# Gated MLP on eight cores: native float32 for every second up group, one convolution a group, paired down products

### What is the reference?

```python
h_res = h_res + mixed @ w_out[l]

h = rmsnorm(h_res, norm2_g[l])
up = causal_dwconv(h @ w_up[l], ffn_conv_w[l])
u_gate, u_val = jnp.split(up, 2, axis=-1)
h_res = h_res + (jax.nn.silu(u_gate) * u_val) @ w_down[l]
```

### Which lines change?

Units of odd up groups are no longer split: they are used as they are, in float32, with 128 x 128 tiles of the weights stationary and the activations moving (66 columns), so that the group comes out with channels on partitions and needs no transpose. For that the norm is also computed for all partitions, and normed activations `h2_n` are stored. The split units are numbered anew; three of four go to VectorE, the fourth to GpSimd. The convolution is done for a whole group in five operations instead of twelve, and the SiLU, the gate product and the split of the result once a group too. The high and the low part of the down activations lie side by side (128 columns), so that one matmul with the high weights and one with the low weights take the place of three; the two halves of the 128 output partitions are added at the end.

```diff
-ON_POOL = [m for m in range(len(MLP)) if m % 2]
-ON_VECTOR = [m for m in range(len(MLP)) if m not in ON_POOL]
+SPLIT_MLP = [m for m, (kind, n) in enumerate(MLP) if kind == "down" or n // GROUP_UNITS % 2 == 0]
+SPLIT_NO = {m: i for i, m in enumerate(SPLIT_MLP)}
+ON_POOL = SPLIT_MLP[GROUP_UNITS - 1::GROUP_UNITS]
+ON_VECTOR = [m for m in SPLIT_MLP if m not in ON_POOL]
...
# TensorE
+            def up_native(m, g, i):
+                wait_loaded(pe, MLP[m])
+                pe.wait_ge(sem("n2_rooted"), 5)
+                if g >= 2:
+                    pe.wait_ge(sem("ff_conv"), (g - 1) * CONV_STEPS)
+                for kk in range(KD // GROUP_UNITS):
+                    k = i * KD // GROUP_UNITS + kk
+                    for j in range(GROUP // P):
+                        mm = nc.tensor.matmul(ps[:, 2 + g % 2, j * OWN:(j + 1) * OWN],
+                                              unit_tile(MLP[m], kk * GROUP // P + j), h2_n[:, k, :],
+                                              start=(k == 0 and j == 0),
+                                              stop=(k == KD - 1 and j == GROUP // P - 1))
+                return mm
...
+                for k in range(KD):
+                    mm = nc.tensor.matmul(ps[:, 7, 0:OWN], ones[:], own_sq[:, k, :], start=(k == 0), stop=(k == KD - 1))
...
-                    pe.wait_ge(sem("ff_u_lo"), n + 1)
+                    pe.wait_ge(sem("ff_u_lo"), n // GROUP_BLOCKS + 1)
+                    both = ff_u_parts[:, n, :, :].rearrange("p s t -> p (s t)")
                     for part in range(2):
-                        mm = mlp_products(ps[0:OUT_TOKENS, 4 + part, :], m, (ff_u_hi[:, n, :], ff_u_lo[:, n, :]),
-                                          part * GROUP, n == 0, n == FF_BLOCKS - 1)
+                        cols = slice(part * GROUP, (part + 1) * GROUP)
+                        nc.tensor.matmul(ps[:, 4 + part, :], both, mlp_hi[:, SPLIT_NO[m] % MLP_SLOTS, cols],
+                                         start=(n == 0), stop=False)
+                        mm = nc.tensor.matmul(ps[:, 4 + part, :], both, mlp_lo[:, SPLIT_NO[m] % MLP_SLOTS, cols],
+                                              start=False, stop=(n == FF_BLOCKS - 1))
...
# ScalarE
-            for m in range(MLP_SLOTS):
+            for m in SPLIT_MLP[0:MLP_SLOTS]:
                 split_high(m)
...
# VectorE; twelve operations of 64 columns before
+            def convolve(g):
+                blocks = 2 * GROUP_BLOCKS
+                src = ps[:, 2 + g % 2, 0:blocks * OWN].rearrange("p (q t) -> p q t", t=OWN)
...
+                for i in range(FFN_TAPS):
+                    one = taps[:, :, i:i + 1].broadcast_to([P, blocks, OUT_TOKENS])
+                    if i:
...
+                        nc.vector.tensor_tensor(ff_tap[:], src[:, :, i:i + OUT_TOKENS], one, ALU.mult
+                                                ).then_inc(sem("ff_conv"), 1)
...
+                        nc.vector.tensor_tensor(total, total, ff_tap[:], ALU.add).then_inc(sem("ff_conv"), 1)
+                    else:
+                        nc.vector.tensor_tensor(total, src[:, :, 0:OUT_TOKENS], one, ALU.mult
+                                                ).then_inc(sem("ff_conv"), 1)
...
+                if i == 1 and 1 <= g <= GROUPS:
+                    if g % 2:
+                        dve.wait_ge(sem("up_turned"), g // 2 + 1)
+                    else:
+                        dve.wait_ge(sem("kv_done"), len(KV) + g * GROUP_UNITS)
+                    convolve(g - 1)
...
+                if SPLIT_NO.get(m, len(MLP)) + MLP_SLOTS < len(SPLIT_MLP):
+                    split_mlp(SPLIT_MLP[SPLIT_NO[m] + MLP_SLOTS])
             dve.wait_ge(sem("kv_done"), len(KV) + len(MLP))
-            nc.vector.tensor_copy(y_out[:, 1, :], ps[0:OUT_TOKENS, 5, :]).then_inc(sem("y_ready1"), 1)
+            nc.vector.tensor_copy(y_low[:, 1, :], ps[OUT_TOKENS:P, 5, :]).then_inc(sem("y_low1"), 1)
+            for part in range(2):
+                dve.wait_ge(sem(f"y_low{part}"), 1)
+                nc.vector.tensor_tensor(y_out[:, part, :], ps[0:OUT_TOKENS, 4 + part, :], y_low[:, part, :], ALU.add
+                                        ).then_inc(sem(f"y_ready{part}"), 1)
```

More of the change, by code:

```diff
@@ L320, in build_trunk @@
         r_norm2 = sb(ctx, "r_norm2", [OWN, 1])
-        ff_conv = sb(ctx, "ff_conv", [P, 4, 2, OUT_TOKENS])
-        ff_silu = sb(ctx, "ff_silu", [P, 4, OUT_TOKENS])
+        ff_conv = sb(ctx, "ff_conv", [P, 2, 2 * GROUP_BLOCKS, OUT_TOKENS])
+        ff_tap = sb(ctx, "ff_tap", [P, 2 * GROUP_BLOCKS, OUT_TOKENS])
+        ff_silu = sb(ctx, "ff_silu", [P, 2, GROUP_BLOCKS, OUT_TOKENS])
         h2_hi = sb(ctx, "h2_hi", [P, KD, OWN], F32R)
         h2_lo = sb(ctx, "h2_lo", [P, KD, OWN], F32R)
+        h2_n = sb(ctx, "h2_n", [P, KD, OWN])
+        r_rows = sb(ctx, "r_rows", [P, OWN])
         mlp_hi = sb(ctx, "mlp_hi", [P, MLP_SLOTS, UNIT], F32R)
@@ L327, in build_trunk @@
         y_out = sb(ctx, "y_out", [OUT_TOKENS, 2, D // 2])
+        y_low = sb(ctx, "y_low", [OUT_TOKENS, 2, D // 2])
         ff_u = sb(ctx, "ff_u", [P, FF_BLOCKS, OUT_TOKENS])
-        ff_u_hi = sb(ctx, "ff_u_hi", [P, FF_BLOCKS, OUT_TOKENS], F32R)
-        ff_u_lo = sb(ctx, "ff_u_lo", [P, FF_BLOCKS, OUT_TOKENS], F32R)
+        ff_u_parts = sb(ctx, "ff_u_parts", [P, FF_BLOCKS, 2, OUT_TOKENS], F32R)
         mlp_lo = sb(ctx, "mlp_lo", [P, MLP_SLOTS, UNIT], F32R)
@@ L398, in build_trunk, with group_blocks @@
         UNIT_USED = sem("unit_used")
-        def blocks_of_group(g):
-            return range(g * GROUP_BLOCKS, (g + 1) * GROUP_BLOCKS) if 0 <= g < GROUPS else ()
+        def group_blocks(g):
+            return slice(g * GROUP_BLOCKS, (g + 1) * GROUP_BLOCKS)
+        CONV_STEPS = 2 * FFN_TAPS - 1
         def wait_low(engine, m):
-            if m in ON_POOL:
+            if m not in SPLIT_NO:
+                engine.wait_ge(sem("kv_done"), len(KV) + m + 1)
+            elif m in ON_POOL:
                 engine.wait_ge(sem("w_lo"), len(KV) + ON_POOL.index(m) + 1)
@@ L474, in split_low @@
         def split_low(engine, ops, m):
-            engine.wait_ge(sem("w_hi"), len(KV) + m + 1)
+            slot = SPLIT_NO[m] % MLP_SLOTS
+            engine.wait_ge(sem("w_hi"), len(KV) + SPLIT_NO[m] + 1)
             place, i = PLACE[MLP[m]]
-            return ops.tensor_tensor(mlp_lo[:, m % MLP_SLOTS, :], UNIT_PLACES[place][:, i * UNIT:(i + 1) * UNIT],
-                                     mlp_hi[:, m % MLP_SLOTS, :].bitcast(F32), ALU.subtract)
+            return ops.tensor_tensor(mlp_lo[:, slot, :], UNIT_PLACES[place][:, i * UNIT:(i + 1) * UNIT],
+                                     mlp_hi[:, slot, :].bitcast(F32), ALU.subtract)
         @block.sync
@@ L540, in _ @@
             pool.dma_start(sel_raw[:], selects).then_inc(sem("selects_loaded"), 16)
-            nc.gpsimd.memset(v_tok[64:TP, :, :], 0.0).then_inc(sem("v_tok_zeroed"), 1)
-            pool.wait_ge(sem("v_tok_zeroed"), 1)
+            nc.gpsimd.memset(v_tok[64:TP, :, :], 0.0).then_inc(sem("pool_start"), 1)
+            pool.wait_ge(sem("pool_start"), 1)
             for rows in (n_hl, g_hl, b_hl):
-                nc.gpsimd.memset(rows[2 * R_GRP:P, :].bitcast(F32), 0.0).then_inc(sem("rows_zeroed"), 1)
-            pool.wait_ge(sem("rows_zeroed"), 3)
+                nc.gpsimd.memset(rows[2 * R_GRP:P, :].bitcast(F32), 0.0).then_inc(sem("pool_start"), 1)
+            pool.wait_ge(sem("pool_start"), 4)
             def solve_after(j):
@@ L691, in spread @@
             def spread(select, rows):
-                pe.wait_ge(sem("rows_zeroed"), 3)
+                pe.wait_ge(sem("pool_start"), 4)
                 for half in range(2):
@@ L977, in mlp_products @@
                 hi, lo = x
-                w_hi_at, w_lo_at = (w[:, m % MLP_SLOTS, at:at + GROUP] for w in (mlp_hi, mlp_lo))
+                w_hi_at, w_lo_at = (w[:, SPLIT_NO[m] % MLP_SLOTS, at:at + GROUP] for w in (mlp_hi, mlp_lo))
                 nc.tensor.matmul(out, hi, w_hi_at, start=first, stop=False)
@@ L983, in turn_up @@
             def turn_up(g):
-                pe.wait_ge(sem("up_taken"), g + 1)
+                pe.wait_ge(sem("up_taken"), g // 2 + 1)
                 if g >= 2:
-                    pe.wait_ge(sem("ff_v"), (g - 1) * GROUP_BLOCKS * FFN_TAPS)
+                    pe.wait_ge(sem("ff_conv"), (g - 1) * CONV_STEPS)
                 for j in range(GROUP // P):
-                    mm = nc.tensor.transpose(ps[:, 2 + g % 2, j * OWN:(j + 1) * OWN], up_tok[:, g % 2, j * P:(j + 1) * P],
+                    mm = nc.tensor.transpose(ps[:, 2 + g % 2, j * OWN:(j + 1) * OWN], up_tok[:, g // 2 % 2, j * P:(j + 1) * P],
                                              const("ident", OWN, OWN))
@@ L999, in second_norm @@
                 mm.then_inc(sem("n2_sum"), 1)
+                for k in range(KD):
+                    mm = nc.tensor.matmul(ps[:, 7, 0:OWN], ones[:], own_sq[:, k, :], start=(k == 0), stop=(k == KD - 1))
+                mm.then_inc(sem("n2_sum"), 1)
```

(106 more changed lines are left out.)

### What did one profiled run look like?

How to read it: one execution, slowest core, us unless ns; L and a number is a source line. 1 busy time by engine, 2 the same in 40 slices (tenths; PEclk the granted TensorE clock), 3 DMA queues, 4 the chain that set the end, 5 groups by cost and what they waited for, 6 DMA issues and landing times.

```text
span 581.0 us, 9630 instructions; the slowest of 8 cores (571.8 to 581.0 us)
## 1 busy us (share of the span) xinstructions
PE 503.2 (87%) x3900; PEld 443.9 (76%) x3900; DVE 399.8 (69%) x665; ACT 222.3 (38%) x365; POOL 198.6 (34%) x141
## 2 busy tenths in 40 slices
PE   0399998998999989999669799999998997788986
PEld 0299997998989989999547688999898754444543
DVE  2865896883177766679977442599406399999995
ACT  3554415332543424421013312111221585756651
POOL 1742221313112212239870020000013395565674
PEclk9999999999989999999877855799898998988989
DMA  8906342544433434434000640300498999978200
GB/s 227 306 3 180 111 142 87 135 120 135 133 122 109 147 88 148 127 107 146 11 8 27 190 134 20 127 2 1 146 324 287 296 333 329 320 240 252 117 0 19
DMA packets 32160, 83.59 MB, mean 144 GB/s; under 512 B 12067, under 2 KB 12067, under 8 KB 32117
## 3 DMA queue, kind: packets, MB, share of 16 engines
q1 hardware_dynamic: 26072, 80.55, 44.0%
q10 hardware_dynamic: 5693, 1.15, 1.1%
q0 software_dynamic: 352, 1.28, 0.8%
HBM read 81.62 MB, written 1.36 MB: 143 GB/s over the span
## 4 chain that ended last, share of the span: by engine, by line
PE 43%; DVE 41%; issue 6%; ACT 5%; DMA 4%; ACTq 0%; SPq 0%; DVEq 0%; POOLq 0%
PE ps L597 11%; DVE mlp_lo L478 7%; PE ps L947 7%; DVE conv_out L1479 5%; PE ps L646 4%; DVE ff_conv L1791 4%; DVE ff_u_lo L1811 3%; DVE tanh_out L445 2%; PE ps L878 2%; DVE conv_out L449 2%; PE ps L902 2%; PE ps L851 2%; PE ps L860 2%; DVE ff_conv L1788 2%; PE ps L913 2%
## 5 line engine op out<-in xcount | busy, mean ns | idle before, releaser
L552 POOL TENSOR_TENSOR w_lo<-ring,w_hi 128x1024 fp32r<-128x1024 f32 x24 | 59.0, 2461 | 154.2 <-ACT w_hi L1039 154.0
L597 PE MATMUL ps<-h_hi,w_hi 128*128 128x264 f32 x384 | 83.0, 298 | 4.1 <-POOL w_lo L552 4.1
L597 PE MATMUL ps<-h_lo,w_hi 128*128 128x264 f32 x384 | 78.8, 287 | 0.0
L597 PE MATMUL ps<-h_hi,w_lo 128*128 128x264 f32 x384 | 78.8, 287 | 0.0
L646 PE MATMUL ps<-h_own,ring 128*128 128x66 f32 (+1 forms) x576 | 68.1, 272 | 0.0
L646 PEld LDWEIGHTS ps<-h_own,ring 128*128 128x128 f32 x576 | 67.3, 192 | 0.0
L597 PEld LDWEIGHTS ps<-h_hi,w_hi 128*128 128x128 f32 x384 | 61.3, 192 | 5.3 <-POOL w_lo L552 4.4
L478 POOL TENSOR_TENSOR mlp_lo<-ring,mlp_hi 128x1024 fp32r<-128x1024 f32 x10 | 25.7, 2569 | 103.8 <-ACT mlp_hi L1299 103.8
L597 PEld LDWEIGHTS ps<-h_lo,w_hi 128*128 128x128 f32 x384 | 60.3, 190 | 0.0
L597 PEld LDWEIGHTS ps<-h_hi,w_lo 128*128 128x128 f32 x384 | 60.3, 191 | 0.0
L1479 DVE SCALAR_TENSOR_TENSOR conv_out<-conv_in,prm,conv_out 128x528 f32<-128x528 f32 x48 | 47.7, 994 | 1.5
(11 more groups left out here) (278 smaller groups left out, 1090.1 us busy)
## 6 DMA issues: line engine op xcount, KB each, us to landing
ring<-in_w_units SPq DMA_DIRECT2D x86, 512.0 KB, 5.3
late<-in_w_units SPq DMA_DIRECT2D x8, 2048.0 KB, 10.6
m_mem<-in_w_units SPq DMA_DIRECT2D x4, 2048.0 KB, 10.0
v_mem<-in_w_units SPq DMA_DIRECT2D x4, 1536.0 KB, 10.7
x_in<-in_x_t SPq DMA_DIRECT2D x4, 528.0 KB, 8.9
x_t_blocks<-tri_solved SPq DMA_DIRECT2D x6, 96.0 KB, 3.8
sel_raw<-in_selects POOLq DMA_DIRECT2D x1, 512.0 KB, 10.8
small_raw<-in_w_small SPq DMA_DIRECT2D x1, 384.0 KB, 11.4
```

The source lines that it names most:

```text
L552: nc.gpsimd.tensor_tensor(w_lo[:, u % 2, :], ring[:, slot, :], w_hi[:, u % 2, :].bitcast(F32), ALU.subtract).then_inc(sem("w_lo"), 1)
L597: mm = nc.tensor.matmul(out[:, half, :], a(s, k), x[:, k, half * HL:(half + 1) * HL], start=start and n == 0, stop=stop and n == 2)
```

### What were the times without the change?

| | |
|---|---|
| time, median of 3 | 582.04 us (581.59 to 582.23) |
| profiled execution, its own time | 582.9 us |
| its span, slowest core | 581.0 us |
| busy, whole span | PE 503.2 us, DVE 399.8, ACT 222.3, POOL 198.6 |
| busy, 400 to 581 us | PE 156.65 us, DVE 134.07, ACT 89.62, POOL 85.53 |
| DMA, 430 to 581 us | 33.78 MB, mean 224 GB/s |

### What was predicted before the run?

It took the stage before to wait mostly for low parts of the weights. Up groups end at 535 us, 27 us of down products give 562 us, the tail a span of 567 us, plus 1 us: 568 us, range 558 to 577.

### Did it help?

New time over old: 1.0332, so slower.

With the change the kernel takes 601.21 us (median of 4, 599.44 to 602.14) against 581.82 us before on the same chip: ratio 1.0332, 95% interval 1.0301 to 1.0364. It is slower by 3.3%, and the forecast of 568 us missed on the wrong side.

A forecast was written before the change was run, and what follows sets the result against it.

The forecast's parts named there:

- waiting for low parts of the weights: Stage from first up product to last output copy, 122.7 us: TensorE needs less, the rest is mostly this waiting.
- a native group costs 7.5 us of TensorE: Up groups left in float32, five of eleven: 7.5 us of TensorE each, against 5.5 + 0.5 before.
- 3 us are enough for the clock and all waits in the up groups: Up groups: an allowance of 3 us for clock and waits, added to an end near 532 us without waits.
- The up groups were to end near 535 us: End of the up groups: near 532 us if TensorE never waits, 535 us with 3 us allowed.
- the price of a native product: Native float32 matmul: 0.25 us at 96 columns from the output projection, 0.24 us at 66 by busy time over count.
- that sum: TensorE in the up groups: split groups 36 us, native 37.5 us, norms 3 us, ending near 532 us without waits.
- the down stage takes 27 us: Down products after the up groups: sixteen units split meanwhile, 14.5 us on VectorE then 10.8 us on GpSimd; 27 us taken.
- the tail is 4.7 us: End of the kernel after the down stage: was 4 us and gains an addition of 0.7 us.
- The way to slower that was named: Native matmuls don't overlap, 272 ns a record; five groups take 87 us instead of 37.5, about 617 us; slower overall 0.06.

### Why the change made the kernel slower, and where the prediction failed

The cause is TensorE's clock. Each of the native groups but the first begins with 1.5 to 2.2 us in which TensorE waits for VectorE to empty the one PSUM bank that these groups share. Behind that idle stretch the granted clock falls to 0.5, the lower of its two levels (1.2 instead of 2.4 GHz), and the native products don't bring it back: a group takes 12.2 to 13.8 us instead of 7.3, and the split group behind it begins at the lower level as well. With useless products in place of the idleness, and nothing else changed, the kernel takes 572.31 us instead of 601.21, and is 1.6% faster than the kernel before (ratio 0.9841) instead of 3.3% slower. With a second bank, which takes the wait away, it takes 572.44 us. With the wait put back ahead of one group, that group ran near 0.5 on six of the eight cores and its neighbours at 1.0; on the two others it kept the full clock, so the idle stretch lets the clock fall and does not force it. The Trainium skill, page "TensorE: Matmul & The Clock Gate", section "What's actually happening", states that the clock is gated down by default and that activity releases it. The filled stretch agrees with that; a native group shows that a busy engine alone did not release it here, with TensorE busy for all of 9.4 us at 0.5.

Point by point:

- That waiting for low parts of the weights, and not TensorE's work, set the pace of the stage before: borne out in the main. There TensorE waited 15.5 us for them, and 22.5 us in the kernel without native products but with the rest of the change, whose time fell by only 0.5%. The clock was a second part, which this step left out: four stretches of 3.4 us at 0.5 in the stage before, some 7 us lost (an estimate: half of their time).
- That a native group costs 7.5 us of TensorE: right at full clock, 7.34 us in the first group and 7.4 us in all of them with the idleness filled. Wrong for four of five groups as the kernel stood.
- That 3 us are enough for the clock and all waits in the up groups: this step failed, and the prediction gives no working for it. The up groups were to end near 535 us; they ended at 561.6 us. What the 3 us stood for came to about 36 us on the slowest core: 21.9 us that the four slow native groups took over their full-clock time, 7.4 us of waits, and some 7 us in the split products behind them. The falls in the old trace were short: about 3 us in the output projection, the native stream of 96 columns that is one of the two rows behind the price of a native product. None of them told that a stream of 66 columns would stay at the lower clock to its end. (The terms of that sum end at 531 us and not at 532, which changes nothing.)
- Beneath it lay a wait that the diff shows and the prediction does not name: odd groups use one bank, so a native group needs the convolution of the native group before, and that convolution stands in VectorE's program behind a low part that needs the split group's first unit. The wait alone is 7.4 us over four groups.
- That the down stage takes 27 us: too small. It ran from 561.6 to 592.9 us, partly at the lower clock, and 33 us with two banks (530.3 to 563.2 us on the slowest core), where low parts from VectorE were still what it waited for.
- That the tail is 4.7 us: 592.85 to 597.6 us, right.
- The way to slower that was named, native matmuls that don't overlap and cost 272 ns a record (617 us): not what happened. They overlap; at the lower clock they lie 10.24 / 48 = 0.213 us apart, at the higher 0.112.

With two banks the span of the profiled execution was 568.0 us, against 567 forecast, but by luck, with two errors that cancel: the up groups ended 5 us earlier than the sum has them, at 530.3 us, and the down stage took 6 us more.

### What carries over to other kernels?

When a stage is turned into another kind of matmul, read what TensorE waits for ahead of it, and read the granted clock behind such waits, on several cores; a wait of 2 us cost here about 5 us more in the native products that followed it. Where results leave through one bank, ask which engine empties it and what stands ahead of that in its program. A second bank, or products that only keep the engine busy, brought back the same 29 us.

### What did the runs show of the hardware?

- In the changed kernel idle stretches of 1.3 to 2.2 us ahead of native products of 66 columns were followed by a fall of the granted clock to 0.5 in 32 of 32 cases on eight cores. With one such stretch a core (2.15 us, native groups on two banks) it was 6 of 8, and with native products of 96 columns 19 of 32. What decides is not shown.
- Native groups of 66 columns with no idle stretch before or in them never fell: 8 in the changed kernel, 32 with two banks, 40 with the stretch filled. They took 7.3 to 7.4 us at 1.0.
- No fallen group of 66 columns got the clock back before its end (32 in the changed kernel, 8 with two banks), in one of them with TensorE busy for all of 9.4 us at 0.5. All 19 fallen groups of 96 columns did, after 6.8 or 10.2 us, and the output projection, also 96 columns, after some 3 us. Split products of 512 columns had it back 2.8 to 3.9 us into their group on the slowest core of the changed kernel.
- A VectorE addition of two operands in SBUF took 2.07 us beside a GpSimd subtraction and 0.43 us without; a multiplication that reads PSUM took 0.42 us beside the same subtraction.
